# Norm vectors of a two-layer hybrid decoder: summed and spread by one 128x128 matrix of ones, with root and inverse on 128x256 in PSUM

## The edit

`ones` becomes a 128x128 matrix. `columns` and `spread` go; `sums` takes their place: the matrix of ones is the weights, the tile of squares (128x256) the moving operand, and the result is the sum, already on all partitions, in the PSUM region where `spread` used to put the final numbers. The root (ScalarE) and the inverse (VectorE) are then taken on that 128x256 region, in place in PSUM, one instruction each per vector where there was one for all columns of a site. `ncol`, `rcol` and the semaphore `rcol_ready` go; `inverses` now raises `rstd_ready`. The steps stay behind the same chunks, but those of `spread` are gone, and `gla_columns` loses a wait for `st_ready`.

```
-        ones = sb("ones", [P, 1])
+        ones = sb("ones", [P, P])
...
-        ncol = sb("ncol", [P, 12])
-        rcol = sb("rcol", [P, 12])
...
+        R_X, R_S5, R_LRU, R_MLA = ps[:, B_BU, 0:T], ps[:, B_BU, 0:T], ps[:, B_B, 0:T], ps[:, B_B, T:]
+        R_CQ, R_CKV = ps[:, B_B, 0:T], ps[:, B_B, T:]
+        R_GLA = (ps[:, B_BU, T:], ps[:, B_Y, 0:T], ps[:, B_Y, T:], ps[:, B_A, 0:T])
...
-            def columns(sums, bank):
-
-                for i, tiles in enumerate(sums):
-                    for b in range(2):
-                        for n, s in enumerate(tiles):
-                            last = mm(ps[:, bank, 2 * i + b:2 * i + b + 1], s[:, P * b:P * b + P], ones[:, :],
-                                      start=(n == 0), stop=(n == len(tiles) - 1))
+            def sums(dsts, squares):
+
+                for d, tiles in zip(dsts, squares):
+                    for n, s in enumerate(tiles):
+                        last = mm(d, ones[:, :], s, start=(n == 0), stop=(n == len(tiles) - 1))
                 last.then_inc(cols_ready, 1)
-
-            def spread(dsts, count):
-
-                pe.wait_ge(rcol_ready, count)
-                for i, d in enumerate(dsts):
-                    for b in range(2):
-                        last = mm(d[:, P * b:P * b + P], rcol[:, 2 * i + b:2 * i + b + 1].to_broadcast([P, P]),
-                                  kc[:, K_ID:K_ID + P], start=True, stop=True)
-                last.then_inc(rstd_ready, 1)
...
-                columns([(sx, ssq[:, 0, :], ssq[:, 1, :])], B_Y)
-                spread([ps[:, B_BU, 0:T]], c_l + 1)
+                sums([R_X], [(sx[:, :], ssq[:, 0, :], ssq[:, 1, :])])
...
-                    columns([(ssq[:, 2, :],), (ssq[:, 3, :],)], B_Y)
+                    sums([R_CQ, R_CKV], [(ssq[:, 2, :],), (ssq[:, 3, :],)])
...
-                    columns([(sx,)], B_Y)
+                    sums([R_S5], [(sx[:, :],)])
...
-                              50: lambda: spread([ps[:, B_B, 0:T], ps[:, B_B, T:]], c_l + 2), 70: glu_columns,
-                              74: lambda: spread([ps[:, B_BU, 0:T]], c_l + 3)})
+                              70: glu_columns})
...
-                        pe.wait_ge(st_ready, it + 1)
-                        columns([(ssq[:, i, :],) for i in (2, 3, 4)], B_B)
-
-                    def gla_spread():
-                        spread([ps[:, B_BU, T:], ps[:, B_Y, 0:T], ps[:, B_Y, T:]], c_l + 4)
+                        sums(R_GLA[:3], [(ssq[:, i, :],) for i in (2, 3, 4)])
...
-                        columns([(ssq[:, 0, :],), (ssq[:, 1, :],)], B_B)
+                        sums([R_LRU, R_MLA], [(ssq[:, 0, :],), (ssq[:, 1, :],)])
...
-                        columns([(ssq[:, 5, :],)], B_A)
-                    if c == 5:
-                        spread([ps[:, B_A, 0:T]], c_l + 6)
+                        sums(R_GLA[3:], [(ssq[:, 5, :],)])
...
-            def rms(count, cols, n, eps, bank=B_Y):
+            def rms(count, dsts, sizes, eps):
 
                 act.wait_ge(cols_ready, count)
-                A(ncol[:, 0:cols], ps[:, bank, 0:cols], ACT.Sqrt, bias=eps, scale=1.0 / n).then_inc(rms_ready, 1)
+                for d, n in zip(dsts, sizes):
+                    last = A(d, d, ACT.Sqrt, bias=eps, scale=1.0 / n)
+                last.then_inc(rms_ready, 1)
...
-            def reciprocals(count, cols):
+            def inverses(count, dsts):
+
                 dve.wait_ge(rms_ready, count)
-                V.reciprocal(rcol[:, 0:cols], ncol[:, 0:cols]).then_inc(rcol_ready, 1)
+                for d in dsts:
+                    last = V.reciprocal(d, d)
+                last.then_inc(rstd_ready, 1)
...
-                steps[48] = [lambda: reciprocals(c_l + 2, 4)]
+                steps[48] = [lambda: inverses(c_l + 2, [R_CQ, R_CKV])]
...
-                        steps[2] = [lambda: reciprocals(c_l + 4, 6)]
+                        steps[2] = [lambda: inverses(c_l + 4, R_GLA[:3])]
...
-                        steps[30] = steps[30] + [lambda: reciprocals(c_l + 5, 4)]
+                        steps[30] = steps[30] + [lambda: inverses(c_l + 5, [R_LRU, R_MLA])]
...
-                        reciprocals(c_l + 6, 2)
+                        inverses(c_l + 6, R_GLA[3:])
```

More of the change, by code:

```diff
@@ L164, in trunk @@
         hf_ready, h_hi_ready, h_ready = sem("hf_ready"), sem("h_hi_ready"), sem("h_ready")
-        cols_ready, rms_ready, rcol_ready, rstd_ready = (sem("cols_ready"), sem("rms_ready"), sem("rcol_ready"),
-                                                         sem("rstd_ready"))
+        cols_ready, rms_ready, rstd_ready = sem("cols_ready"), sem("rms_ready"), sem("rstd_ready")
         rope_made, consts_made = sem("rope_made"), sem("consts_made")
@@ L539, in gate_pair @@
                         steps[0] = [gla_columns, mla_q]
-                        steps[3] = [gla_spread]
                         steps[28] = [lru_mla_columns]
-                        steps[31] = [lambda: spread([ps[:, B_B, 0:T], ps[:, B_B, T:]], c_l + 5)]
                     for c in range(CH_PAIR):
@@ L574, in _ @@
             pe.wait_ge(last_squared, L + 1)
-            columns([(sx, ssq[:, 0, :], ssq[:, 1, :])], B_Y)
-            spread([ps[:, B_BU, 0:T]], C_LAYER * L + 1)
+            sums([R_X], [(sx[:, :], ssq[:, 0, :], ssq[:, 1, :])])
         @block.scalar
@@ L667, in _ @@
                 n_l, h_l, c_l = l * N_LAYER, l * H_LAYER, l * C_LAYER
-                rms(c_l + 1, 2, D, EPS1)
+                rms(c_l + 1, [R_X], [D], EPS1)
                 split_hi(0, l * 32 + 1)
@@ L714, in latent_root @@
                 def latent_root():
-                    act.wait_ge(cols_ready, c_l + 2)
-                    A(ncol[:, 0:2], ps[:, B_Y, 0:2], ACT.Sqrt, bias=EPS1, scale=1.0 / QR)
-                    A(ncol[:, 2:4], ps[:, B_Y, 2:4], ACT.Sqrt, bias=EPS1, scale=1.0 / KVR).then_inc(rms_ready, 1)
+                    rms(c_l + 2, [R_CQ, R_CKV], [QR, KVR], EPS1)
                 def glu_evac(m):
@@ L741, in _ @@
                 steps[47] = [latent_root]
-                steps[72] = [lambda: rms(c_l + 3, 2, BR, EPS4)]
+                steps[72] = [lambda: rms(c_l + 3, [R_S5], [BR], EPS4)]
                 for c in range(MID_END):
@@ L883, in gla_root @@
                     def gla_root():
-                        act.wait_ge(cols_ready, c_l + 4)
-                        A(ncol[:, 0:6], ps[:, B_B, 0:6], ACT.Sqrt, bias=EPS1, scale=1.0 / (BR // 4)).then_inc(rms_ready, 1)
+                        rms(c_l + 4, R_GLA[:3], [BR // 4] * 3, EPS1)
                     if last:
@@ L890, in gate_pair @@
                             steps[at + 1] = steps.get(at + 1, []) + [lambda p=p: split_y(p)]
-                        steps[29] = [lambda: rms(c_l + 5, 4, BR, EPS1, B_B), silu_set]
+                        steps[29] = [lambda: rms(c_l + 5, [R_LRU, R_MLA], [BR, BR], EPS1), silu_set]
                     for c in range(CH_PAIR):
@@ L926, in _ @@
                     if c == 2:
-                        rms(c_l + 6, 2, BR // 4, EPS1, B_A)
+                        rms(c_l + 6, R_GLA[3:], [BR // 4], EPS1)
                     if c == 6:
@@ L960, in _ @@
                 out_store(7, 1, False)
-            rms(C_LAYER * L + 1, 2, D, EPS1)
+            rms(C_LAYER * L + 1, [R_X], [D], EPS1)
         @block.vector
@@ L1232, in _ @@
                 own.chain(V.tensor_copy(sm[:, :], sm_all[:, l, :]))
-                reciprocals(c_l + 1, 2)
+                inverses(c_l + 1, [R_X])
                 dve.wait_ge(rstd_ready, c_l + 1)
@@ L1299, in _ @@
                     steps[54 + 4 * m] = [lambda m=m: glu_mul(m)]
-                steps[73] = steps.get(73, []) + [lambda: reciprocals(c_l + 3, 2)]
+                steps[73] = steps.get(73, []) + [lambda: inverses(c_l + 3, [R_S5])]
                 for c in range(MID_END):
@@ L1503, in _ @@
                 out_end(7, 1)
-            reciprocals(C_LAYER * L + 1, 2)
+            inverses(C_LAYER * L + 1, [R_X])
             dve.wait_ge(rstd_ready, C_LAYER * L + 1)
```

## The computation

```
def rms_norm(x, g):
    x32 = x.astype(jnp.float32)
    y = x32 * lax.rsqrt(jnp.mean(x32 * x32, axis=-1, keepdims=True) + NORM_EPS)
    return (y * g.astype(jnp.float32)).astype(x.dtype)
...
    for l in range(DEPTH):
        h = rms_norm(x, norm_g[l])
        z = h @ w_in[l]
...
        y_s5 = rms_norm(s5_mixer(...), s5_out_g[l]) * jax.nn.silu(s5_gate)
        y_mla = rms_norm(mla_mixer(...), mla_out_g[l]) * jax.nn.silu(mla_gate)
        y_gla = gla_mixer(...) * jax.nn.silu(gla_gate)
        y_lru = rms_norm(rglru_mixer(...), lru_out_g[l]) * jax.nn.silu(lru_gate)
        y = jnp.concatenate([y_s5, y_mla, y_gla, y_lru], axis=-1)
        x = x + y @ w_out[l]
    return rms_norm(x, final_g)
```

## The kernel as it stood

| | us |
|---|---|
| median of 3 runs | 2888.53 (2886.73 to 2890.14) |
| profiled execution | 2887.51 |
| its span in the trace | 2885.7 |
| TensorE busy in the span | 2804.3 (97%) |
| VectorE busy | 1994.3 (69%) |
| ScalarE busy | 1571.7 (54%) |
| GpSimd busy | 748.0 (26%) |

### One profiled run, no edit

One profiled execution on the slowest core, in us unless ns is written; L12 is line 12 of the kernel. 1 busy time (PEld: TensorE's weight loads), 2 busy tenths in 40 slices (PEclk: granted clock), 3 DMA queues, 4 the chain that ended last, 5 costly groups with the idle time before them and its releaser, 6 DMA issues.

```text
span 2885.7 us, 55833 instructions
## 1 busy us (share of the span) xinstructions
PE 2804.3 (97%) x16152; PEld 2408.0 (83%) x16152; DVE 1994.3 (69%) x3284; ACT 1571.7 (54%) x2812; POOL 748.0 (26%) x813
## 2 busy tenths in 40 slices
PE   6999999999999999999999999999999999999997
PEld 4878888888888888888877788888888888888886
DVE  7799999755556567555568899986556555765555
ACT  5455555655566565444455555556566555644443
POOL 3155455400001023111123555552001010311111
PEclk9999999999999999999999999999999999999998
DMA  6665656655555546776745565655555555577765
GB/s 227 213 186 177 184 174 183 180 168 156 168 155 167 164 149 202 218 210 209 207 144 176 178 183 175 185 179 172 168 156 166 164 154 158 165 213 215 211 209 175
DMA packets 276412, 522.65 MB, mean 181 GB/s; under 512 B 30912, under 2 KB 33872, under 8 KB 275280
## 3 DMA queue, kind: packets, MB, share of 16 engines
q1 hardware_dynamic: 257360, 477.13, 54.9%
q10 hardware_dynamic: 18944, 44.18, 4.7%
HBM read 508.60 MB, written 16.78 MB: 182 GB/s over the span
## 4 chain that ended last, share of the span: by engine, by line
PE 44%; DVE 3%; issue 2%; ACT 1%; POOL 0%; DVEq 0%; ACTq 0%; POOLq 0%
PE ps L294 25%; PE ps L293 13%; PE ps L443 1%; DVE w L973 1%; PE ps L326 1%; PE ps L456 0%; PE ps L452 0%; PE ps L296 0%; DVE zb L1510 0%; PE ps L337 0%; DVE yy L1042 0%; ACT w L590 0%; PE ps L304 0%; DVE g L1036 0%; PE ps L465 0%
## 5 line engine op out<-in xcount | busy, mean ns | idle before, releaser
L294 PE MATMUL ps<-hb,w 128*128 128x512 f32 x5824 | 2049.6, 395 | 8.6 <-POOL hb L1540 6.1
L973 DVE TENSOR_TENSOR w<-raw,w 128x512 fp32r<-128x512 f32 x1760 | 1293.0, 741 | 793.7 <-ACT w L590 785.9
L590 ACT ACTIVATE w<-raw 128x512 fp32r<-128x512 f32 x1760 | 1092.7, 629 | 1034.3 <-PE ps L294 1032.7
L293 PE MATMUL ps<-hb,w 128*128 128x256 f32 x5690 | 1623.2, 285 | 21.5 <-DVE w L973 20.0
L294 PEld LDWEIGHTS ps<-hb,w 128*128 128x128 f32 x5824 | 1091.1, 188 | 251.2 <-issue 6.7
L293 PEld LDWEIGHTS ps<-hb,w 128*128 128x128 f32 x5690 | 1074.5, 189 | 69.0 <-DVE w L973 39.1
L294 PE MATMUL ps<-gl,w 128*128 128x512 f32 x640 | 226.5, 395 | 0.0
L1691 POOL TENSOR_TENSOR nf<-zb 128x256 f32 (+1 forms) x60 | 51.8, 864 | 537.2 <-DVE zb L1478 531.7
L294 PE MATMUL ps<-w,hb 128*128 128x512 f32 x512 | 179.2, 393 | 0.0
L293 PE MATMUL ps<-gl,w 128*128 128x256 f32 x560 | 156.5, 280 | 0.0
L1544 POOL TENSOR_TENSOR sx<-yl 128x256 f32<-128x256 f32 x16 | 15.6, 975 | 504.3 <-DVE yl L1344 504.3
(11 more groups left out here) (299 smaller groups left out, 2477.7 us busy)
## 6 DMA issues: line engine op xcount, KB each, us to landing
raw<-in_w SPq DMA_DIRECT2D x1763, 256.0 KB, 2.8
mlaw<-in_mlaw ACTq DMA_DIRECT2D x16, 768.0 KB, 4.2
mlaw<-in_mlaw ACTq DMA_DIRECT2D x16, 512.0 KB, 3.5
gate<-xres ACTq DMA_DIRECT2D x32, 256.0 KB, 4.2
xres<-zb ACTq DMA_DIRECT2D x32, 256.0 KB, 3.5
zb<-in_x SPq DMA_DIRECT2D x8, 512.0 KB, 7.4
xres<-in_x SPq DMA_DIRECT2D x4, 1024.0 KB, 6.4
s5w<-in_s5w ACTq DMA_DIRECT2D x16, 256.0 KB, 2.7
```

Of the source, the lines that this page charges most:

```text
L293: mm(acc[:, T:], a_lo, m_hi, start=False, stop=False, skip_group_check=True)
L294: last = mm(acc, a_hi, m_both, start=(k == 0), stop=(k == nk - 1), skip_group_check=True)
L590: A(w2[:, d, :, 0, :], raw[:, s, :, :], ACT.Copy).then_inc(hi_ready, 1)
L973: V.tensor_tensor(w2[:, d, :, 1, :], raw[:, s, :, :], w2[:, d, :, 0, :].bitcast(F), ALU.subtract).then_inc(w2_ready, 1)
```

## Expected

TensorE was taken to set the pace through most of the span, VectorE at the output projection; 6.8 us for two layers plus 1.6 for the x norms made 8.4, so 2896.9 us, range 2889 to 2904.

## Timing with the edit

The kernel needs nearly the same time, 0.39% more.

The changed kernel takes 2898.12 us (median of 7 runs, 2897.82 to 2899.2), the kernel before 2886.93 us (7 runs, 2886.0 to 2890.14): a ratio of 1.0039 with a 95% interval from 1.0029 to 1.0049, or 11.2 us slower. The prediction was 2896.9 us, slower, with a range from 2889 to 2904. The profiled executions differ by 10.6 us of span (2885.7 before, 2896.3 after).

The account below looks back on a forecast made before the run.

Parts of the forecast that it names:

- The inverse's price: VectorE's inverse on 128x256 in PSUM, extended from narrower widths at 6.25 ns per element: 1.76 us each.
- B: Rival: the inverse runs at a plain operation's rate, 0.42 us, giving 2882.6 us; chance 0.05.
- C: Rival: a steeper price per element, 0.28 us more per inverse (2.03 us), giving 2902.1 us; chance 0.15.
- The eight repeats: Iterative divide at eight cycles per element: some 2.28 us per inverse, sum 9.9 us higher; rows spoke for nearer six.
- The output site: LRU, MLA and last head, where VectorE already bounds: three inverses make the last `y_mul` 3.7 us later per layer.
- Rival A: Three chunks prepared ahead and VectorE's idle time cover every inverse inside a layer: 2882.7 us, not slower; chance 0.12.
- Latents and GLU: Per layer: latents' two inverses make TensorE wait 1.0 us, net +0.2; GLU's inverse is covered, -0.4 us.
- Three GLA heads: Three inverses, 5.04 us, delay the query rotation; the saved spread becomes a wait at the keys: net -0.1 us per layer.
- Norm of x: Both layer starts and the end, uncovered: longer root +0.21, inverse to first product +0.33; +0.54 us each, +1.6 in all.
- the bound of -1.3 on the sums: At the norms of x, the sums' change against the columns if the clock were at its upper level: -1.3 us.
- Sum: 3.4 us per layer, twice 6.8, with the x norms 8.4 us slower in all.
- The sign that failed: Over the whole span, TensorE's busy time was to fall by some 7 us while the span grows.

Follow-up runs that it names:

- the widths run: Changed kernel with inverses of 64, 128 and 256 elements in SBUF and PSUM, plus one plain product, added after its last product: 2901.89 us, one run.
- the control: The changed kernel measured again with nothing edited: 2897.06 us, ratio 1.0037 to the kernel before.
- the padding run: Changed kernel with 96 unused bytes per partition ahead of the matrix of ones, moving later tiles: 2895.68 us, ratio 1.0027 to the kernel before.

## Afterwards

### Why the prediction was right, point by point

The mechanism was right at each site of the change, as the points below show; that the total came within 1.2 us is in part luck. The prediction started from 2888.5, the median of three runs, 1.6 us above the median of seven. The difference itself was forecast as 8.4 us and measured as 11.2.

- **The inverse's price**: 1.76 us taken from the step between 8 and 32 elements; the median is 1.75 us, and the widths run shows 6.25 ns at every step. Rivals B (0.42) and C (2.03) fall. The eight repeats of the Trainium skill's page "VectorE: DVE Perf Modes" (section "First, the fixed hardware budget") would have been an estimated 8.33 ns per element; no step measured here agrees, and the 9.9 us that would have followed did not come.
- **The output site**: 3.7 us per layer predicted, 3.9 measured (7.80 / 2), and the terms come out one by one in VectorE's rows of the first layer. Later roots and three inverses put 5.3 us into the queue (5.4 predicted). The stops of 0.41 and 0.27 us that go give back 0.8 (0.9). Shorter splits give back 0.6 (0.8): the pair that took 1.94 us beside GpSimd's addition takes 1.26 where GpSimd rests. The last `y_mul` is 4.47 us later, 0.55 of which it brought along. Rival A, that the cover holds, fails here in full: with the site undone the change is level with the kernel before. At latents and heads it fails in part, by the new waits, and for the GLU it holds.
- **Latents and GLU**: +0.2 and -0.4 per layer predicted, together -0.4 for two layers; measured -0.79. The wait of 1.0 us was there (0.98). The GLU's inverse cost nothing, as said: no wait of TensorE follows it.
- **Three GLA heads**: -0.1 per layer predicted, -0.19 measured, with the new wait at the keys (0.84 us).
- **Norm of x**: +0.54 each, 1.6 in all. From the start of the sums to the first product it is now 5.22, 6.17 and 4.98 us, where it was 4.51, 5.61 and 4.51: +0.71, +0.56 and +0.47, 1.74 in all. At the final norm the sums ran at the lower clock in this execution (0.55) but not in the control, where they took 1.53 us at a granted clock of 1.00 and the norm came out at 3.85 us, 0.66 shorter than before: the bound of -1.3 on the sums was a real case and not only a bound. So the 1.6 us forecast is met by this execution's clock, and 0.6 is what the control has.
- **Sum**: -0.79 - 0.38 + 7.80 + 1.74 = 8.4 us, the 8.4 predicted. The other 2 us of the 10.6 between the traces are the gate loop's +2.06, a term that the prediction does not have. By the padding run it came with the change all the same, at least in part through the size of its tiles: a matrix of 512 bytes per partition for a column of 4, and two tiles of 48 bytes gone.
- **The sign that failed**: TensorE's busy time was to fall by some 7 us. In the first trace it fell by 0.5, in the control by 6.1 (2804.3 to 2798.2). Columns and spreads are gone in both, so the rest of the first trace's busy time is pace: the gate loop, and stretches that differ from one execution to the next.

### What to carry to other kernels

An operation with a high price per element should see as few elements per partition as the algorithm allows: the old columns inverted 2 per partition where the new way inverts 256, the same 256 values on all 128 partitions, and matmuls that were saved cannot pay for that in a queue that is already the bound. Read the price of such an operation from two widths of it in the trace, and look at each place for what stands behind it in its queue: at the latents and heads an order with gaps removed the cost, at the output site what helped was less work (an order with gaps was not tried there). When a function moves to another engine, count its table loads as instructions in that queue.

### What the runs showed of the hardware that was not expected

**TensorE's pace depends on where tiles lie.** At the same granted clock of 1.00 the gate loop is 1.9 us shorter per layer than in the control when the tiles declared behind the matrix of ones lie 96 bytes further on (1.1 to 1.9 us against all eight traces without the shift). Which tile it is, and by what mechanism a matmul of other tiles is slowed, these runs leave open.

**It also has two paces by chance.** In the output loop the accumulator halves take 22.2 and 22.6 us by turns, at a granted clock of 1.00 in both; which half is the slow one differs between two traces of the same program, and between the two layers of the control. What sets the phase stays open.

**VectorE and GpSimd keep each other waiting.** In the state-space branch's start-up, VectorE's product of 512 elements (L1042 before, L1022 after) and GpSimd's (L1564, L1544) come together. In the kernel before it went one way, in the kernel after the other:

```profile
165.17 3.47 POOL L1564 TENSOR_TENSOR lg<-g,tab 128x512 f32<-128x512 f32 x1 [3.07 <-DVE g L1036]
...
165.59 0.68 DVE L1042 TENSOR_TENSOR yy<-g,tab 128x512 f32<-128x512 f32 x1
```

```profile
165.81 1.65 POOL L1544 TENSOR_TENSOR lg<-g,tab 128x512 f32<-128x512 f32 x1 [3.07 <-DVE g L1016]
...
166.24 1.76 DVE L1022 TENSOR_TENSOR yy<-g,tab 128x512 f32<-128x512 f32 x1
```

Either GpSimd takes 3.47 us instead of 1.65, or VectorE 1.76 instead of 0.68, though GpSimd started first in both cases, by as much (0.42 and 0.43 us): the starts do not tell which of the two will wait. What comes behind moves by 1.3 us. The Trainium skill's page "SBUF — State Buffer" (section "SBUF: two separate sides") says that the two share a pair of ports, which one of them holds for a whole instruction while the other is blocked; the durations agree with that. The control's trace has this jump at the same place in the first layer and another in the second, where the first trace has none, so the jumps say nothing about the change.
